# A hybrid decoder trunk on eight cores: three kinds of 128x128 turns moved from TensorE to the DMA queue, and four small shifts of order

## The chip, the cores and the metric

The kernel runs on the 8 cores of one Trainium2 chip. Each core has five engines that run side by side, each with its own in-order list of instructions: TensorE (PE; its weight loads are listed as PEld), VectorE (DVE), ScalarE (ACT), GpSimd (POOL) and SyncE (SP), which here only issues DMAs. They wait for each other on semaphores. The metric is the device time of the slowest core in microseconds. Each core does one prompt of 2048 tokens and 16 sample sequences of 4 tokens; the cores do not talk to each other.

## The reference

One layer, computed once, for a prompt and for samples (cut to what matters here):

```python
xn = _rmsnorm(h, norm_mix); proj = xn @ w_in            # q, fg, iv, og, ca, cg, 512 columns each
forget = lb + (1.0 - lb) * sigmoid(fg)
o, s_new = _hgrn2_scan(silu(q), 1.0 - forget, iv, log(forget), s0)   # 4 heads of 128 x 128
o_a = (_rmsnorm(o, hgrn_out_norm) * silu(og))
u = ca * sigmoid(cg)
z = depthwise_conv31(concat(buf0, u)) + bias
o_b = silu(layernorm(z))
h = h + concat(o_a, o_b) @ w_out
h = h + (silu(xn2 @ w_ffn_gate) * (xn2 @ w_ffn_up)) @ w_ffn_down     # xn2 = _rmsnorm(h, norm_ffn)
h = h + sigmoid(_rmsnorm(h, norm_ple) @ w_ple_gate) * (p_l @ w_ple_proj)
y = _rmsnorm(h, norm_final)
```

## The kernel before

All order is written out by hand, one list for each engine. The 2048 prompt tokens are 16 tiles of 128 (`i`), in four groups of four (`g` = 0 to 3); the 64 sample tokens are tile 16.

**Stage 1, mixing (to about 345 us).** For each group PE computes the input projection in chunks of 16 or 8 matmuls (`in_chunk`, names f, q, v, og, cg, ca). `turns_and_scores(g)` follows: `k_turn` turns the decayed keys `qk[:, h, 1, :]` of the four heads by 16 PE transposes into a PSUM bank pair, ACT's `k_out` copies them into `ks[:, h, 0, :]`, and `scores` multiplies keys and queries. `updates(g, c)` multiplies the turned keys with V, DVE's `state_step` carries the state from chunk to chunk, ACT's `Sb` casts it, and `out_tile` forms the heads' output. DVE scales that into `ctok` (`head_out`), and PE's `cat_turn(g, c)` turns it, four transposes each, into PSUM; DVE's `cat_out` scales it with the head norm's weights (`vec[:, 32:33]`) into `cat`. `out_proj` of group g-1 runs in the middle of group g, between `updates` and `out_tile`. The convolution (`conv`) reads `u` through a round trip to HBM (`store_u`, `load_u4` on SP). In group 0 `updates` stands between the ca chunks 1 and 2, in the others behind ca 3.

A layer norm over channels closes each group: PE's `norm_sums`, then ACT `mean_square`, DVE `variance`, `z_less_mean`, the decays of the next group (ACT `logs`, DVE `log_sums`, `qk_head`), DVE `z_scaled`, ACT `ln_out`, ACT `cg_act`. `scores` takes its PSUM banks from chunks that `og_act` and `cg_act` drain, as there are six banks and each `bank(...)` waits for the last reader of the tile before.

**Stage 2, FFN (to 675 us).** `unit(k)`, 110 of them, on PE, with the samples' mixing between the first ones; `k_turn_S` turns the samples' keys between `unit(4)` and `unit(5)`.

**Stage 3, down projection and per-layer gate (from 675 us).** For each tile i PE does `down(i, 0)`, `gates(i - 2)`, `down(i, 1)`, `turn3(i - 1)`. `turn3` is eight PE transposes of `xn3`, the normed tile that ACT's `h2_norm` writes (a Square with sum, POOL's `rstd`, then a Copy with scale). DVE's `x3_turned` multiplies the turned tile with the norm's weights (`vec[:, 16:24]`) into `xn3T`, which `gate_half` reads. `h2` adds the down projection, `gated`, `h3` and `out_y` finish the tile, and SP stores it and loads the next one (`load_hd(i + 4)`). The last tiles have their own written order: `h3_square(14)`, `sq_S(3)`, `gate(15)` on ACT, `out_y(14)`, `gain_S(3)`, `gated(15)` on DVE.

SP's list matters here: behind the loads of w_ca it issues `load_x(6)`, `load_x(7)`; at the end of group 1 it waits for `xn1(14)` to issue `load_x(16)`; at the end of group 2 it issues `load_x2`, four reads of 512 KB.

Of the kernel before, what the change touches and what calls it, by code (L numbers as in the profile page):

```python
# [10 lines left out]
D = 1024  # L11
# [100 lines left out]
def build_once(counts, places, places_t):  # L112
# [24 lines left out]
    nfin = din("nfin", [1, D])  # L137
# [95 lines left out]
    wpp = at("wpps", 99328, [128, 2, D], BF16)  # L233
    gfin = at("gfin", 107520, [128, D], F32)
# [86 lines left out]
    def sync(e):  # L321
# [58 lines left out]
        for g in range(NG):  # L380
            store_u(g, 0)
# [5 lines left out]
            if g == 0:  # L387
# [3 lines left out]
                load_u4(g, 3)  # L391
                load_x(10)
# [37 lines left out]
        def load_hist(g):  # L430
            if g < 2:
                e.wait_ge(*W("ct_ps", 15))
# [47 lines left out]
        for i in range(4):  # L480
            load_hd(i)
# [213 lines left out]
    def pe(e):  # L695
# [75 lines left out]
        def k_turn(g, pr):  # L771

            pk = tbank(("kt", g, pr), "kt", g, pr)
            for h in (2 * pr, 2 * pr + 1):
                e.wait_ge(*W("nk", g, h))
                for c in range(4):
                    ins = e.transpose(out=pk[:, (h % 2) * 512 + c * 128:(h % 2) * 512 + c * 128 + 128], in_=qk[:, h, 1, c * 128:c * 128 + 128], identity=ident_b[:])
            ins.then_inc(*N("kt_ps", g, pr))

# [9 lines left out]
        def updates(g, c):  # L789
# [4 lines left out]
            for h in H4:  # L794
                e.wait_ge(*W("kt", g, h // 2))
# [26 lines left out]

        def cat_turn(g, c):
            pk = tbank(("ct", g, c), "cat", g, c)
            e.wait_ge(*W("ctok", g, c, 3))
            for h in H4:
                ins = e.transpose(out=pk[:, 128 * h:128 * h + 128], in_=ctok[:, c, 128 * h:128 * h + 128], identity=ident_b[:])
            ins.then_inc(*N("ct_ps", 4 * g + c))
# [174 lines left out]
        def turns_and_scores(g):  # L1003
            k_turn(g, 0)
            k_turn(g, 1)
# [17 lines left out]
        in_chunk(0, "ca", 1)  # L1023
        for c in range(4):
# [3 lines left out]
        in_chunk(0, "ca", 2)  # L1028
        in_chunk(0, "ca", 3)
# [15 lines left out]
        for c in range(4):  # L1045
            cat_turn(0, c)
# [5 lines left out]
        for g in range(1, NG):  # L1052
# [49 lines left out]
            for c in range(4):  # L1102
                cat_turn(g, c)
# [17 lines left out]
        cat_turn(3, 0)  # L1121
        cat_turn(3, 1)
        unit(2)
        norm_sums(3)
        cat_turn(3, 2)
        cat_turn(3, 3)
        unit(3)
        norm_sums_gone(3)
        unit(4)
        k_turn_S()  # L1130
        unit(5)
# [49 lines left out]
        def gate_half(i, half):  # L1181
# [3 lines left out]
            e.wait_ge(*W("xn3T", i))  # L1185
# [33 lines left out]
        for i in range(15):  # L1219
# [4 lines left out]
            if i:  # L1224
                turn3(i - 1)
# [3 lines left out]
        turn3(14)  # L1229
# [13 lines left out]
    def act(e):  # L1243
# [35 lines left out]
        def sq_S(n):  # L1279
# [69 lines left out]
        def decays(g, h):  # L1349
# [4 lines left out]
            elif g:  # L1354
                e.wait_ge(*W("ct_ps", 4 * g - 1))
# [90 lines left out]
        k_out(0, 0)  # L1446
        k_out(0, 1)
# [26 lines left out]
        for g in range(1, NG):  # L1474
# [3 lines left out]
            if g < 3:  # L1478
                x_square(4 * g + 7)
# [5 lines left out]
            cg_act(g)  # L1485
            if g == 2:
# [3 lines left out]
            k_out(g, 0)  # L1490
            k_out(g, 1)
# [142 lines left out]
        def h2_norm(i):  # L1634
# [3 lines left out]
            if i >= 2:  # L1638
                e.wait_ge(*W("x3T_ps", i - 2))
# [651 lines left out]
```

## Time and profile before

| what | value |
|---|---|
| median of 3 runs | 927.41 us (926.63 to 930.39) |
| the profiled execution's own time | 925.66 us |
| its span on the slowest core (core 5) | 924.0 us (all cores 920.2 to 924.0) |
| PE busy, instructions | 886.1 us, 5791 |
| DVE, ACT, POOL busy | 436.1, 383.1, 163.1 us |
| PE busy in 18.4 to 102.6 us (first group's part) | 80.40 of 84.20 us |
| PE busy in 102.6 to 450.0 us (rest of mixing) | 337.21 of 347.40 us |
| PE busy in 450.0 to 889.2 us (FFN, down, gates) | 439.20 of 439.20 us |
| PE busy in 889.2 to 924.0 us (last tiles) | 25.28 of 34.80 us |

The profile page gives each engine's busy time and the costliest groups of instructions. The timeline lists one engine's instructions in order of time, neighbours of one kind merged; a merged row's duration overlaps the next row's start by the pipeline's depth, so the cost of a piece of PE's work is read from start to start.

### The profile page before, as it was taken

How to read it: one execution, taken by the hardware profiler on the slowest of the kernel's cores; microseconds unless marked ns; L12 is line 12 of the kernel's file. 1: busy time of each engine (PE TensorE's matmuls, PEld its weight loads, DVE VectorE, ACT ScalarE, POOL GpSimd, SP SyncE). 2: the span in 40 equal slices, each digit the busy share in tenths (PEclk: the TensorE clock that was granted, in tenths of full speed). 3: DMA queues.
4: the chain of work that ended last, by engine and by line, in shares of the span. 5: the costliest groups of instructions: out<-in, count | busy, mean ns of one | idle time of the engine just before them, and what ended most of it. 6: DMA issues, size and time to landing. Idle time of an engine off the chain costs nothing.

```text
span 924.0 us, 17029 instructions; the slowest of 8 cores (920.2 to 924.0 us)
## 1 busy us (share of the span) xinstructions
PE 886.1 (96%) x5791; PEld 460.4 (50%) x5791; DVE 436.1 (47%) x670; ACT 383.1 (41%) x679; POOL 163.1 (18%) x289
## 2 busy tenths in 40 slices
PE   3999999999999999999999999999999999999995
PEld 2454455445455544444764645646454444444463
DVE  3375587487566754597322211212213444444445
ACT  2674766685475556545321211111123333333323
POOL 6413103101300311232110000100011122121112
PEclk9998999999999999999999999999999999999998
DMA  9966637506667683953099860410641232332311
GB/s 184 157 158 143 108 70 227 163 13 167 184 79 167 167 225 101 192 149 92 13 146 168 120 92 1 63 30 1 91 103 32 68 97 71 75 95 52 97 61 58
DMA packets 70124, 98.81 MB, mean 107 GB/s; under 512 B 4363, under 2 KB 53131, under 8 KB 70025
## 3 DMA queue, kind: packets, MB, share of 16 engines
q1 hardware_dynamic: 40409, 68.33, 26.6%
q0 software_dynamic: 29632, 29.40, 23.1%
q8 instruction: 50, 0.82, 0.4%
q14 instruction: 33, 0.27, 0.1%
HBM read 100.83 MB, written 27.13 MB: 138 GB/s over the span
## 4 chain that ended last, share of the span: by engine, by line
PE 80%; DVE 7%; issue 5%; ACT 4%; DMA 2%; POOL 1%; DVEq 0%; ACTq 0%; SPq 0%; POOLq 0%
PE pg L879 31%; PE pg L1161 16%; PE pg L735 10%; PE pg L1187 6%; PE pg L852 4%; PE pg L767 3%; PE pg L1195 1%; PE pt L717 1%; DMA hist<-sc 1%; DVE L L1757 1%; PE pg L733 1%; PE pt L1178 1%; DMA hst<-xp 1%; ACT V L1246 1%; ACT L L1247 1%
## 5 line engine op out<-in xcount | busy, mean ns | idle before, releaser
L879 PE MATMUL pg<-xn2T,slot 128*128 128x512 bf16 (+1 forms) x1600 | 289.3, 342 | 0.0
L879 PEld LDWEIGHTS pg<-xn2T,slot 128*128 128x128 bf16 x1600 | 155.3, 98 | 128.9 <-issue 3.8
L1991 DVE TENSOR_TENSOR hid<-hid,pg 128x512 bf16<-128x512 bf16 (+1 forms) x110 | 65.3, 594 | 207.7 <-PE pg L879 202.2
L1161 PE MATMUL pg<-wdn,hid 128*128 128x512 bf16 x704 | 156.7, 379 | 0.0
L1246 ACT ACTIVATE hid<-pg 128x512 bf16<-128x512 f32 (+1 forms) x110 | 57.3, 521 | 220.9 <-PE pg L879 220.9
L1161 PEld LDWEIGHTS pg<-wdn,hid 128*128 128x128 bf16 x704 | 68.3, 98 | 79.3
L520 POOL TENSOR_SCALAR ss<-ss 128x1 f32<-128x1 f32 (+1 forms) x65 | 23.8, 366 | 376.1 <-ACT junk L1246 195.3
L735 PE MATMUL pg<-xnT_odd,win 128*128 128x512 bf16 x256 | 60.6, 392 | 2.6 <-DVE xnT_odd L1682 1.6
L2128 DVE TENSOR_TENSOR hd<-hd,pg 128x512 f32<-128x512 f32 x32 | 22.0, 688 | 82.3 <-PE pg L1161 82.3
L735 PE MATMUL pg<-xnT_even,win 128*128 128x512 bf16 x256 | 59.1, 388 | 1.9 <-DVE xnT_even L1682 1.5
L1187 PE MATMUL pg<-wpgs,xn3T 128*128 128x512 bf16 x256 | 60.5, 379 | 0.0
L852 PE MATMUL pg<-wout,cat 128*128 128x512 bf16 x256 | 56.4, 379 | 0.0
L2144 DVE TENSOR_TENSOR yb<-yb,pg 128x512 f32<-128x512 f32 x32 | 21.9, 687 | 44.4 <-ACT yb L1246 44.4
L735 PEld LDWEIGHTS pg<-xnT_odd,win 128*128 128x128 bf16 x256 | 24.9, 100 | 34.7 <-issue 9.1
L735 PEld LDWEIGHTS pg<-xnT_even,win 128*128 128x128 bf16 x256 | 25.0, 100 | 33.1 <-issue 5.9
L1246 ACT ACTIVATE yb<-pg 128x512 f32<-128x512 f32 x33 | 19.6, 596 | 50.7 <-PE pg L1187 48.3
L1187 PEld LDWEIGHTS pg<-wpgs,xn3T 128*128 128x128 bf16 x256 | 24.8, 98 | 29.6
L852 PEld LDWEIGHTS pg<-wout,cat 128*128 128x128 bf16 x256 | 24.8, 98 | 28.9
L522 POOL TENSOR_TENSOR ss<-ss,mhalf 128x1 f32<-128x1 f32 (+1 forms) x65 | 36.7, 564 | 10.0 <-POOL ss L520 0.8
L1246 ACT ACTIVATE xn<-hd 128x1024 bf16<-128x1024 f32 x16 | 16.9, 1057 | 46.9 <-DVE hd L2128 46.9
L717 PE MATMUL pt<-ident_b,xtok 128*128 128x128 bf16 (+1 forms) x264 | 20.7, 229 | 14.0 <-DVE xtok L1841 12.9
L1246 ACT ACTIVATE ybj<-hd 128x1024 bf16<-128x1024 f32 x16 | 16.9, 1056 | 36.1 <-DVE hd L2150 32.6
(254 smaller groups left out, 1118.7 us busy)
## 6 DMA issues: line engine op xcount, KB each, us to landing
u<-uds SPq DMA_DIRECT2D x64, 135.0 KB, 3.5
hst<-xp SPq DMA_DIRECT2D x16, 512.0 KB, 7.2
h1s<-hst SPq DMA_DIRECT2D x16, 512.0 KB, 3.8
hd<-h1s SPq DMA_DIRECT2D x16, 512.0 KB, 5.7
yp<-yb SPq DMA_DIRECT2D x15, 512.0 KB, 3.8
xst<-xp SPq DMA_DIRECT2D x11, 512.0 KB, 6.7
win<-w_in POOLq DMA_DIRECT2D x5, 1024.0 KB, 24.6
slot<-wg POOLq DMA_DIRECT2D x5, 1024.0 KB, 13.1
```

Source lines behind the costliest of these rows:

```text
L520: e.tensor_scalar(out=ss[:r, n, i:i + 1], in0=ss[:r, n, i:i + 1], scalar1=1.0 / D, scalar2=EPS, op0=ALU.mult, op1=ALU.add).then_inc(*N("ms ...
L522: e.tensor_tensor(out=ss[:r, n, i:i + 1], in0=ss[:r, n, i:i + 1], in1=mhalf[:r, 0:1], op=ALU.pow).then_inc(*N("rs%d" % n, i))
L717: ins = e.transpose(out=pk[:, k * r:(k + 1) * r], in_=xtok[:r, at_, k * 128:(k + 1) * 128], identity=ident_b[:r, :r])
L735: ins = e.matmul(bk[:], lhsT=w[:, k, 128 * n:128 * n + 128], rhs=xnT_of(g)[:, k, :], start=(k == 0), stop=(k == 7))
L767: ins = e.matmul(bk[32 * b:32 * b + 32, :], lhsT=diag[:, c, 8 * b + m, :], rhs=u4[:, c % 2, b, 4 * m:4 * m + 512], start=(m == 0), stop=(m ...
L852: ins = e.matmul(bk[:], lhsT=lhs, rhs=wout[:, half, k, :], start=(k == 0), stop=(k == 7))
L879: ins = e.matmul(bk[:, :cn], lhsT=w[:, k, 128 * n:128 * n + 128], rhs=xn2T[min(col, 3)][:, k, c0 - 512 * min(col, 3):c0 - 512 * min(col, 3 ...
L1161: ins = e.matmul(bk[:], lhsT=hid[:, k, tok(i)], rhs=wd[:, k, 512 * half:512 * half + 512], start=(k == 0), stop=(k == 21))
L1187: ins = e.matmul(bk[:], lhsT=xn3T[:, i % 2, k, :], rhs=wpg[:, half, k, :], start=(k == 0), stop=(k == 7))
L1246: return e.activation(out=out, in_=in_, func=func, scale=scale, **more)
L1991: e.tensor_tensor(out=h_, in0=h_, in1=B.at(("ff", k_, 1))[:, :cn], op=ALU.mult).then_inc(*N("hid", k_))
L2128: e.tensor_tensor(out=hd[i % 4][:r, sl], in0=hd[i % 4][:r, sl], in1=B.at(("dn", i, half))[:r, :], op=ALU.add).then_inc(*N("h2", i, half))
```

## The change

- The keys of all groups are turned by four DMA transposes on SP's queue (`turn_k`), straight into `ks`; `k_turn` and `k_out` go. `updates` waits for their landing. In SP's list they stand at the head of each group.
- The heads' output is turned by four DMA transposes (`turn_cat`), straight into `cat`; `cat_turn` goes. `cat_out` now scales `cat` in place, and stands in the next group, behind `conv_in(g, 1)`; for group 3 it stays where it was.
- `xn3` of tiles 0 to 14 is turned by one DMA transpose each (`turn_x3`), straight into `xn3T`. The norm's weights are applied before, by DVE's new `h2_norm` (one multiplication of the f32 tile with the row scale and the broadcast weights `gple`, a new load), in the place of ACT's Copy and of DVE's `x3_turned`.
- `x_square(4g + 7)` of ACT moves behind `cg_act`, and `x_norm(4g + 7)` of DVE behind `cat_out`; in PE's list ca 2 and 3 move ahead of the transposes, in group 0 ahead of `updates` too (with DVE's `conv_in(0, 2)` and `(0, 3)`).
- `k_turn_S` moves behind `unit(5)`. In the last tiles `out_y(14)` moves behind tile 15's `h3`, `gain_S(3)` between its halves, and `sq_S(3)` behind its first sigmoid.

```diff
+        def turn_k(g):
+            e.wait_ge(*W("nk", g, 3))
+            for h in H4:
+                e.dma_start_transpose(out=ks[:, h, 0, :].rearrange("p (c t) -> p c t", t=128), in_=qk[:, h, 1, :]).then_inc(*Dm("kt_in%d" % (h // 2), g, h))
+
+        def turn_cat(g, cs):
+            for c in cs:
+                e.wait_ge(*W("ctok", g, c, 3))
+                if g == 0 and c == 0:
+                    e.wait_ge(*W("xn1", 7))
+                elif g:
+                    e.wait_ge(*W("out_ps", 4 * g - 1, 1))
+                e.dma_start_transpose(out=cat[:, :, 0, 128 * c:128 * c + 128], in_=ctok[:, c, :]).then_inc(*Dm("ct_in", g, c))
...
         for g in range(NG):
+            turn_k(g)
             store_u(g, 0)
...
                 load_u4(g, 3)
+                turn_cat(0, range(4))
                 load_x(10)
...
+            turn_cat(g, range(2))
+            turn_cat(g, (2, 3))
             load_h(i0 + 4)
...
+        def turn_x3(i):
+            e.wait_ge(*W("xn3", i))
+            if i >= 2:
+                e.wait_ge(*W("pg_ps", i - 2, 1))
+            e.dma_start_transpose(out=xn3T[:, i % 2, :, :], in_=xn3[i % 2][:]).then_inc(*Dm("x_in%d" % (i % 2), "x3", i))
...
             if i + 4 < NT:
                 load_hd(i + 4)
+            if i + 2 < 15:
+                turn_x3(i + 2)
...
         def updates(g, c):
...
-                e.wait_ge(*W("kt", g, h // 2))
+                if h % 2 == 0:
+                    e.wait_ge(*W("kt_in%d" % (h // 2), g, h + 1))
...
         turns_and_scores(0)
         in_chunk(0, "ca", 0)
         in_chunk(0, "ca", 1)
+        in_chunk(0, "ca", 2)
+        in_chunk(0, "ca", 3)
         for c in range(4):
             updates(0, c)
         transposes(4, "xT", "xnT")
         transposes(5, "xT", "xnT")
-        in_chunk(0, "ca", 2)
-        in_chunk(0, "ca", 3)
...
         unit(4)
+        unit(5)
         k_turn_S()
-        unit(5)
...
             down(i, 1)
-            if i:
-                turn3(i - 1)
...
         def cat_out(g, c):
-            e.wait_ge(*W("ct_ps", 4 * g + c))
...
+            e.wait_ge(*W("ct_in", g, 3))
+            sl = cat[:, :, 0, 128 * c:128 * c + 128]
+            e.tensor_scalar(out=sl, in0=sl, scalar1=vec[:, 32:33], scalar2=None, op0=ALU.mult, op1=ALU.bypass).then_inc(*N("cat", g, c))
...
+        def h2_norm(i):
+            e.wait_ge(*W("rs2", i))
+            e.wait_ge(*W("ss2", i))
+            e.wait_ge(*W("h2", i, 1))
...
+            e.scalar_tensor_tensor(out=xn3[i % 2][:], in0=hd[i % 4][:], scalar=ss[:, 2, i:i + 1], in1=gple[:], op0=ALU.mult, op1=ALU.mult).then_inc(*N("xn3", i))
...
-        out_y(14)
-        gain_S(3)
         for half in range(2):
             gated(15, (half,))
...
+                gain_S(3)
...
         mean_S(3)
+        out_y(14)
```

## Rows read from the trace of the kernel before

**Rows 1.** The page, busy time of each engine, its share of the span, instructions.
```profile
PE 886.1 (96%) x5791; PEld 460.4 (50%) x5791; DVE 436.1 (47%) x670; ACT 383.1 (41%) x679; POOL 163.1 (18%) x289
```
**Rows 2.** Busy time by stretch: us, then busy and instructions by engine, clock, DMA, GB/s.
```profile
675.40:889.20 213.80, 213.80 (x1078) 100.35 (x1076) 87.68 (x99) 66.56 (x100) 39.80 (x73) 1.00 0.30 78
```
**Rows 3.** Timeline of PE in stage 3: start, duration, instructions (one tile's cycle).
```profile
708.51 0.61 PE L1178 MATMUL pt<-ident_b,xn 128*128 128x128 bf16 x8
708.95 4.91 PE L1161 MATMUL pg<-wdn,hid 128*128 128x512 bf16 x22
...
722.77 0.61 PE L1178 MATMUL pt<-ident_b,xn 128*128 128x128 bf16 x8
```
**Rows 4.** Timeline of POOL in stage 3, the second instruction of that tile's rstd.
```profile
712.06 0.55 POOL L522 TENSOR_TENSOR ss<-ss,mhalf 128x1 f32<-128x1 f32 x1
```
**Rows 5.** Timeline of PE, group 1, turns of the heads' output.
```profile
169.28 0.62 PE L827 MATMUL pt<-ident_b,ctok 128*128 128x128 bf16 x8
170.53 0.78 PE L827 MATMUL pt<-ident_b,ctok 128*128 128x128 bf16 x8 [0.62 <-DVE cat L1813]
171.14 3.62 PE L735 MATMUL pg<-xnT_even,win 128*128 128x512 bf16 x16
```
**Rows 6.** Timeline of PE around key turns (L777), scores (L785), ca chunks, updates (L796).
```profile
127.08 0.87 PE L785 MATMUL pg<-qk 128*128 128x128 bf16 x8 [0.89 <-ACT z L1246]
...
135.75 1.06 PE L796 MATMUL pg<-V,ks 128*128 128x128 bf16 x16
...
205.18 3.61 PE L735 MATMUL pg<-xnT_even,win 128*128 128x512 bf16 x16
...
213.89 1.06 PE L796 MATMUL pg<-V,ks 128*128 128x128 bf16 x16
...
286.28 1.06 PE L777 MATMUL pt<-ident_b,qk 128*128 128x128 bf16 x16
```
**Rows 7.** Timeline of DVE (last z_scaled), then of ACT (cg_act), group 1.
```profile
124.75 0.69 DVE L1829 TENSOR_TENSOR z<-z,lnA 128x512 f32<-128x512 f32 x1
...
126.25 2.04 ACT L1246 ACTIVATE z<-pg 128x512 f32<-128x512 f32 x4
```
**Rows 8.** Timelines of SP, ACT, DVE and PE in group 0.
```profile
56.44 0.80 SPq L329 DMA_DIRECT2D xst_b<-xp  x2
...
62.60 1.06 ACT L1246 ACTIVATE junk<-xst_b 128x1024 bf16<-128x1024 f32 x1 [0.15 <-DMA xst_b<-xp]
...
62.69 0.69 DVE L1784 TENSOR_SCALAR Y<-pg 128x512 f32<-128x512 f32 x1
...
74.50 6.43 PE L735 MATMUL pg<-xnT_odd,win 128*128 128x512 bf16 x16 [1.58 <-DVE xnT_odd L1682]
```
**Rows 9.** SP ahead of the key turns of groups 2 and 3: issue, instructions of one line, landing.
```profile
203.40 0.58 SPq L329 DMA_DIRECT2D xst<-xs  x1
...
L372 SPq DMA_DIRECT2D xn2T<-x2s x4: 587/1098/4217, 269.6 to 278.5; - x4
...
DMA to landing us min/median/max: 8.3/11.4/14.3
```
**Rows 10.** The page, DMA issues: KB each, median us from issue to landing.
```profile
u<-uds SPq DMA_DIRECT2D x64, 135.0 KB, 3.5
...
hist<-sc SPq DMA_DIRECT2D x4, 240.0 KB, 8.0
```
**Rows 11.** Groups of DVE: cat_out of before (busy us, mean ns).
```profile
L1813 DVE TENSOR_SCALAR cat<-pt,vec 128x512 bf16<-128x512 bf16 x16 | 7.0, 479 | 6.7 <-PE pt L827 6.7
```
**Rows 12.** Timeline of PE at the samples' key turn.
```profile
345.79 0.38 PE L908 MATMUL pt<-ident_b,nkS 128*64 128x128 bf16 x4 [1.27 <-DVE nkS L2087]
```
**Rows 13.** Timeline of DVE in the last tiles.
```profile
911.96 1.28 DVE L2158 SCALAR_TENSOR_TENSOR yb<-hd,ss,gfin 128x1024 f32<-128x1024 f32 x1 [0.92 <-POOL ss L522]
913.16 0.69 DVE L1719 TENSOR_TENSOR hd<-hd,vec 128x512 f32<-128x512 f32 x1
...
919.71 1.41 DVE L2216 SCALAR_TENSOR_TENSOR yb<-hd,ss,gfin 128x512 f32<-128x512 f32 x2
```

More of the change, by code:

```diff
@@ L233, in build_once @@
     wpp = at("wpps", 99328, [128, 2, D], BF16)
+    gple = at("gple", 103424, [128, D], F32)
     gfin = at("gfin", 107520, [128, D], F32)
@@ L431, in load_hist @@
             if g < 2:
-                e.wait_ge(*W("ct_ps", 15))
+                e.wait_ge(*W("ct_in", 3, 3))
             else:
@@ L478, in load_hd @@
             e.dma_start(out=hd[i % 4][:, 0:512] if i == 16 else hd[i % 4][:], in_=h1sT if i == 16 else h1s[tok(i), :]).then_inc(*Dm("hd_in%d" % (i % 4), i))
-        for i in range(4):
-            load_hd(i)
+        def turn_x3(i):
[3 more added lines that the diff above has]
+            e.dma_start_transpose(out=xn3T[:, i % 2, :, :], in_=xn3[i % 2][:]).then_inc(*Dm("x_in%d" % (i % 2), "x3", i))
+        load_hd(0)
+        load_hd(1)
+        e.dma_start(out=gple[:], in_=nple.partition_broadcast(128)).then_inc(*Dm("gfin"))
+        load_hd(2)
+        load_hd(3)
+        turn_x3(0)
+        turn_x3(1)
         for i in range(15):
@@ L769, in conv @@
             B.drop(("cv", g, c))
[L771 to L778, printed above, removed]
         def scores(g, h):
@@ L821, in ln_stat @@
             e.matmul(ln_sum(g, 2), lhsT=ones_b[:], rhs=lnsq[:, c, :], start=(c == 0), stop=(c == 3)).then_inc(*N("ln_use", g, c))
[L823 to L828, printed above, removed]
         def out_proj(i):
@@ L1228, in pe @@
         down_S()
-        turn3(14)
         down(15, 1)
@@ L1485, in act @@
             cg_act(g)
+            if g < 3:
+                x_square(4 * g + 7)
             if g == 2:
@@ L1905, in dve @@
                     x_norm(4 * g + 6)
-                    x_norm(4 * g + 7)
             if g == 0:
@@ L1916, in dve @@
                 scores_out(0, 3)
+                conv_in(0, 2)
+                conv_in(0, 3)
                 state_step(0, 0)
@@ L1936, in dve @@
                 x_norm(9)
-                for c in range(4):
-                    cat_out(0, c)
                 continue
@@ L1945, in dve @@
             conv_in(g, 1)
+            for c in range(4):
+                cat_out(g - 1, c)
+            if g < 3:
+                x_norm(4 * g + 7)
+            conv_in(g, 2)
+            conv_in(g, 3)
             if g < 3:
@@ L1948, in dve @@
                 x_turned(4 * g + 7)
-            conv_in(g, 2)
-            conv_in(g, 3)
             if g == 3:
@@ L1976, in dve @@
             x2_turned(i0 + 3)
-            for c in range(4):
-                cat_out(g, c)
             if g == 1:
@@ L2160, in dve @@
         for i in range(15):
+            if i:
+                h2_norm(i - 1)
             h2(i, 0)
@@ L2170, in dve @@
         h_ = hd[0][:, 0:512]
+        h2_norm(14)
         h2(15, 0)
@@ L2182, in dve @@
         gain_S(2)
+        h2_norm(15)
         e.wait_ge(*W("pg_ps", 14, 1))
```

65 lines of the change are left out of this document (16 added, 49 removed).

## The prediction

> **What bounds the kernel now.** I read the page's busy times first: PE is busy 886.1 of 924.0 us [rows 1]. A high busy share alone proves nothing, so I cut the span by stage. From 450 to 889 us PE never waits; the stretch from 675.4 to 889.2 shows 213.80 busy in 213.80 [rows 2]. There any PE instruction taken out shortens the run by its start-to-start time, as long as nothing else comes late. In mixing (18 to 450 us) PE is idle some 14 us of 432, in small waits, so the next view was PE's timeline around each removed turn, with the question which wait ends last there. Last came SP's list, as every turn now has a place in it.
>
> **The x3 turns.** The eight transposes of a tile take from 708.51 to 708.95, so 0.44 us, and PE's cycle is 14.26 us, from turn to turn, without a gap [rows 3]. Fifteen tiles: 15 x 0.44 = 6.6 us less. What is late next? Count from the end of down(i, 1), D = 708.51. POOL's rstd ends at 712.06 + 0.55 = D + 4.1 [rows 4]. h2_norm on DVE is like out_y, one f32 pass of 1024 with a row scale and a broadcast row: 1.28 us [rows 13], so xn3 is there at D + 5.5. The gates that read it stand behind one whole cycle, 13.8 without its turns, and one more half of down, 4.7 (708.95 to 713.7, its 4.91 less the overlap) [rows 3]: D + 18.5. The DMA turn thus has 13 us. Ahead of it on SP are y's store and load_hd, which wait for out_y(i - 2), itself done about when h2(i, 1) is; behind it is the store 14 us later. DVE gains one pass of 1.28 and loses one of about the same; ACT loses its Copy. The turn is hidden unless it takes over 13 us. What no row shows is the price of a DMA turn. Bounds from the nearest rows: 135 KB copies land 3.5 us after issue, 240 KB with short pieces 8.0 [rows 10]. 256 KB by either is under 9. Nothing of the 6.6 is given back.
>
> **The heads' output.** In group 1 the turns take from 169.28 to 171.14, 1.86 us, since the second eight wait 0.62 for DVE [rows 5]; groups 0 and 2 have the same pattern: 3 x 1.86 = 5.6. Group 3 has two blocks of eight with other work between, 0.9. The new turn's result is wanted only in the next group's out_proj, over 40 us later; scaling in place costs DVE four more passes behind conv_in(g, 1) there. The PSUM form takes 479 ns [rows 11]; from SBUF I take 0.3 each, bounds 0.2 and 0.48. With x_norm they push state_step back, whose banks out_proj wants, so PE may lose between 0 and 1.9 in groups 1 and 2; since three out_proj tiles stand between, I take 0.4 each: +0.8. In group 3 the in-place scaling wants a landing some 8 us ahead of its place: nothing.
>
> **The keys.** One block of 16 turns is 0.89 us. Each group has its own answer. **Group 1:** the scores' third head waits 0.89 us, until ACT has drained cg [rows 6], and ACT could not start that before 126.25, behind ln_out(3), which needs DVE's z_scaled(3), done at 125.4 [rows 7]. That chain starts from norm_sums and holds no turn. Taking the 16 turns out only lengthens the wait: 0. Moving x_square ahead or behind changes nothing either, as ACT then waits for DVE. **Group 2:** the same chain, but from there to updates it took 8.71 us (205.18 to 213.89), against 7.80 in group 1 (127.95 to 135.75) [rows 6]; the difference is k_out coming late behind tile 16's square. It goes: -0.9. **Group 3:** turns at 286.28 with no wait behind them [rows 6]: -0.9. For these three the DMA has time: group 1's keys are all written ahead of z_scaled, so before 124.75 [rows 7], and wanted at 135.75, at least 11 us; group 2's turn stands behind load_x(16), issued at 203.40 [rows 9], so at 204 and wanted at 213, 9 us; group 3's stands behind load_x2, whose last read is issued at 278.5 and lands no sooner than 8.3 us later, 286.8 [rows 9], and is wanted behind the scores and four ca chunks, 0.9 + 6.9 behind 286.28, so at 294, 7 us.
>
> **Group 0 is where it gets tight.** SP issues x6 and x7 at 56.44, when w_ca has landed [rows 8]; the keys' turns come right behind, at 57.3, and their data behind 1 MB in the same queue, which lands at 62.5 (ACT's second square) [rows 8]. PE does the four ca chunks, 6.9 us (7.80 less 0.89), from 56.45, and stands at updates at 63.4. Four turns of 128 KB behind that take 3.0 us at the rate of x6 and x7 (1 MB in 6.1 us, its landing included, 0.76 per 128 KB), perhaps 1.5 with the fixed part taken off, and 17 us by the slowest row (240 KB in 8.0 us [rows 10], so 4.3 per 128 KB, one after another). I take 2.5, nearest to the transfer that runs just ahead in the same queue: keys at 65.0, a stall of 1.6. Also the cover between updates and f is gone: from the first state step at 62.69 to f at 74.50 it is 11.8 us, of which 1.2 were conv_in and 0.5 a wait [rows 8]; so f starts some 10.5 after the keys, 75.5. Net for group 0: +1.0, its own 0.89 included.
>
> **The rest.** The samples' key turn loses its wait of 1.27 [rows 12], as unit(5) covers it: -1.3. In the last tiles out_y(14), 1.28 less overlap, and gain_S(3), 0.6, stood ahead of tile 15's products [rows 13] on the way to the last pass at 919.71; ACT, POOL and the last pass move with them: -1.7 of 1.8. Decays now wait for the last head turn instead of ct_ps, long landed: 0. gple's load stands ahead of hd2 and has 13 us: 0.
>
> **Sum.** -6.6 - 5.6 - 0.9 + 0.8 - 0.9 - 0.9 + 1.0 - 1.3 - 1.7 = -16.1. Against the profiled execution's own 925.66: 909.6. The median of the runs stands 1.75 above that, so 911.3.
>
> **The Trainium skill against this.** Its page "VectorE: DVE Perf Modes", The three transpose paths, has a 128x128 turn at 1309 ns by DMA and 390 ns by TensorE. Here the trace shows TensorE at 0.055 us each in a row of eight, so the page's comparison is even worse for the DMA; by its figure one group's 16 blocks would be 21 us, an estimate, if they follow one another. "Advanced Engine Details and Errata", X-Bar Transpose, says on the contrary that turning DMAs are as fast as plain ones. No row decides between them.
>
> **Rivals.** (1) **The turns are slow and do not overlap.** Let t be the time of one group's four turns once the queue is free. PE then stalls t - 0.9 in group 0, t - 11 in group 1, t - 9 in 2, t - 7 in 3. The gain without any stall is 16.1 + 1.6 = 17.7, so the kernel gets slower where 4t - 27.9 passes 17.7, from t = 11.4 on (2.9 us a turn). At the upper bound of 17: 16 + 6 + 8 + 10 = 40 less 17.7 = +22, 949.7. For it: no DMA turn is in the trace, and short pieces double a landing [rows 10]. Against: DMA is mostly idle in these stretches, and four issues in a row overlap. In x3 it stays hidden either way. (2) **Middling turns,** t of 8 to 10: stalls of 7 to 9 in group 0 instead of 1.6, and up to 4 in groups 2 and 3: 917 to 923. (3) **The mixing stage keeps its pace:** the ACT and DVE chain from norm_sums to scores, which already makes group 1's turns worthless, also swallows the heads' turns. Then only x3, the sample turn and the end stay: 6.6 + 1.3 + 1.7 less 1.0 and 0.8: 919.6. Against: the chain starts from norm_sums, and the heads' turns stand ahead of it. (4) **A turn blocks SP,** so that it does not do what it says: it holds the queue while other engines wait for u's round trip; conv(0, 0) has some 16 us there, so a few us at most: about 915.
>
> **How the numbers follow.** Forecast (906 to 916) 0.58; rival 2, 0.12; rival 3, 0.10; rival 4, 0.05; rival 1, 0.15, of which two thirds over 932. The range from 907 to 925 leaves out most of rival 1 and a little below. Half a per cent, 4.6 us, is about what a measurement of this kernel can tell from no change. Faster by more (under 922.8): the forecast, rivals 3 and 4 and over half of 2, 0.80; same 0.07, the rest of 2 and the near edge of 1; slower 0.13, the rest of 1.
>
> **What would show it.** Right: PE's cycle in stage 3 at 13.8 us with no wait at the gates; no turns of qk and ctok on PE, and one block of turns of xn3; group 1's scores waiting about 2 us for ACT; updates of group 0 waiting 1 to 2 us for a DMA and no others; the last DVE pass 1.7 us nearer PE's last gates. Wrong: updates waiting on a DMA in groups 1 to 3 (rival 1), out_proj waiting for state_step by more than 0.5 us (the in-place scaling dearer than taken), or a longer gap at norm_sums (rival 3).

## The result, and the profile after

| | before | changed |
|---|---|---|
| median (lowest to highest, 4 runs each) | 927.40 us (926.63 to 930.39) | 917.56 us (916.73 to 918.12) |
| ratio, 95% interval | | 0.989 (0.9875 to 0.9905) |
| profiled execution's own time | 925.66 us | 917.77 us |
| mean span of its eight cores | 922.65 us | 914.02 us |

The kernel is 9.8 us faster by the medians; 16.1 were forecast. In some executions the cores of one die run at a lower clock and the time is some per cent longer; all ratios here leave these out. The page after, busy time of each engine, granted clock in 40 slices, DMA packets:

```profile
PE 870.0 (95%) x5462; PEld 448.3 (49%) x5543; DVE 436.7 (48%) x671; ACT 357.8 (39%) x655; POOL 155.2 (17%) x289
...
PEclk9996999999999999999999999999999999999999
...
DMA packets 103514, 107.43 MB, mean 117 GB/s; under 512 B 37627, under 2 KB 86395, under 8 KB 103417
```

PE's busy time fell by 16.1 us against [rows 1] (a few matmul records are missing after), by chance the gain forecast; the time fell by less, so PE idles or runs at a lower clock somewhere. The 6 in the fourth slice (69 to 92 us) was 8 before. Who waited for whom on PE's side (us in total, times, longest):

```profile
PE pg L811 <- ACT z L1253: 4.5, 2, 2.3
PE pg L921 <- POOL dgS L605: 3.4, 1, 3.4
PE pg L823 <- DMA ks<-qk: 2.5, 2, 1.9
PE pt L752 <- ACT xtok L1253: 2.4, 2, 2.0
```

The keys' landing (L823 is `updates`) holds PE 2.5 us, in group 0 only. The scores (L811) wait for ACT in groups 1 and 2, 2.3 us where [rows 6] had 0.89 (four of the eight cores wait 1.5 in group 1).

**A ledger by stretch.** For each of the eight cores I took from PE's timeline the start of the scores of group 0 and of `norm_sums` of groups 0 and 3, in both profiles, and averaged. The forecast's terms are sorted into the same stretches:

| stretch, mean of eight cores | before | changed | difference | forecast |
|---|---|---|---|---|
| start to scores(0), the keys' turns in it | 56.63 | 56.44 | -0.2 | -0.9 |
| scores(0) to norm_sums(0) | 42.65 | 45.59 | **+2.9** | 0.0 |
| norm_sums(0) to norm_sums(3) | 234.69 | 231.83 | **-2.9** | -5.2 |
| norm_sums(3) to the end | 588.68 | 580.17 | -8.5 | -10.0 |
| sum | 922.65 | 914.02 | -8.6 | -16.1 |

One pair of profiles is not exact to tenths: among the kernels below, the second stretch differs by up to 1.1 us and the third by up to 0.7 us where their code is the same. The start shows it too. Over the seven kernels here that turn group 0's keys on PE `scores(0)` starts at 57.1 us, over the seven that leave them to DMAs at 56.2: the 0.9 of the forecast, where this one pair shows 0.2.

**Stage 3 did what was forecast.** Timeline of PE over one tile's cycle, then the window of the whole stage, then SP's turn and PE's first gates of one tile:

```profile
703.55 9.66 PE L1171 MATMUL pg<-wdn,hid 128*128 128x512 bf16 x43
713.05 1.89 PE L1197 MATMUL pg<-wpgs,xn3T 128*128 128x512 bf16 x8
...
717.36 2.97 PE L1171 MATMUL pg<-wdn,hid 128*128 128x512 bf16 x12
...
675.71:906.47 230.76, 229.30 (x1284) 108.99 (x1305) 104.11 (x118) 56.87 (x98) 34.24 (x81) 1.00 0.38 94
...
699.40 1.24 SPq L506 DMA_TRANSPOSE xn3T<-xn  x1
```

703.55 to 717.36 is 13.81 us against 14.26 in [rows 3], without a wait at the gates (L1197). The turn issued at 699.40 is read at 713.05, 13.65 us later; it lands after 3.4.

**Group 0 did not.** Timelines of SP, PE, then the window of its slow stretch, all of the slowest core (6):

```profile
57.75 6.09 SPq L372 DMA_TRANSPOSE ks<-qk  x4
...
66.65 0.27 PE L823 MATMUL pg<-V,ks 128*128 128x128 bf16 x2 [1.88 <-DMA ks<-qk]
67.59 1.93 PE L823 MATMUL pg<-V,ks 128*128 128x128 bf16 x14 [0.67 <-DMA ks<-qk]
69.31 1.91 PE L752 MATMUL pt<-ident_b,xtok 128*128 128x128 bf16 x16
73.22 1.01 PE L752 MATMUL pt<-ident_b,xtok 128*128 128x128 bf16 x8 [2.00 <-ACT xtok L1253]
...
80.57 6.00 PE L770 MATMUL pg<-xnT_odd,win 128*128 128x512 bf16 x15 [1.96 <-DVE xnT_odd L1677]
...
70.50:74.50 4.00, 2.00 (x20) 1.76 (x19) 3.79 (x6) 3.30 (x4) 0.00 (x0) 0.50 0.68 157
```

Four turns hold SP's issuing for 6.09 us, the last being issued from 62.5 on, and the last key lands at 67.5, not at 65.0. Then PE waits twice more, and the granted clock of 70.5 to 74.5 us is 0.50, the 1.2 GHz level of the two (1.2 and 2.4 GHz): the f products start at 80.57 us, forecast 75.5, and take 6.0 us. They took 6.43 on the slowest core of before too [rows 8]. On core 5 of the changed kernel they take 3.61, at a granted clock of 1.00:

```profile
77.97 3.61 PE L770 MATMUL pg<-xnT_odd,win 128*128 128x512 bf16 x16 [1.58 <-DVE xnT_odd L1677]
```

The slowest core is not typical for the keys. On the mean of the eight cores the last key lands 9.2 us behind the start of `scores(0)`, near the forecast's 9.4 (65.0 less 55.6, its start of the scores), and PE waits 1.2 us for keys. Which of these is cause, and what else is lost in groups 1 and 2, is the question of the experiments.

### The profile page after: what moved, and what is told of

It is laid out like the page before. It is cut to its first block, busy times and chain, and to the rows that moved or that the text cites. A ratio compares the mean times of both kernels' runs of the same rounds, so it can differ in the third digit from the quotient of the medians.

```text
span 916.2 us, 16392 instructions; the slowest of 8 cores (911.4 to 916.2 us)
## 1 busy us (share of the span) xinstructions
PE 870.0 (95%) x5462; PEld 448.3 (49%) x5543; DVE 436.7 (48%) x671; ACT 357.8 (39%) x655; POOL 155.2 (17%) x289
## 2 busy tenths in 40 slices
DMA packets 103514, 107.43 MB, mean 117 GB/s; under 512 B 37627, under 2 KB 86395, under 8 KB 103417
## 4 chain that ended last, share of the span: by engine, by line
PE 78%; DMA 9%; DVE 4%; issue 4%; ACT 3%; POOL 1%; SPq 1%; DVEq 0%; ACTq 0%; POOLq 0%
PE pg L899 30%; PE pg L1171 16%; PE pg L770 8%; PE pg L872 6%; PE pg L1197 6%; DMA win<-w_in 4%; PE pg L802 3%; DMA slot<-wu 2%; PE pt L752 1%; PE pg L1205 1%; DMA hist<-sc 1%; DMA hst<-xp 1%; PE pg L768 1%; PE pg L835 1%; PE pg L838 1%
## 5 line engine op out<-in xcount | busy, mean ns | idle before, releaser
L1171 PE MATMUL pg<-wdn,hid 128*128 128x512 bf16 x688 | 153.1, 379 | 0.8
L555 POOL TENSOR_SCALAR ss<-ss 128x1 f32<-128x1 f32 (+1 forms) x65 | 14.6, 224 | 378.4 <-ACT junk L1253 195.0
L770 PE MATMUL pg<-xnT_odd,win 128*128 128x512 bf16 x245 | 58.6, 392 | 3.8 <-DVE xnT_odd L1677 2.0
L1197 PE MATMUL pg<-wpgs,xn3T 128*128 128x512 bf16 x250 | 59.7, 379 | 0.4 <-issue 0.2
L1197 PEld LDWEIGHTS pg<-wpgs,xn3T 128*128 128x128 bf16 x256 | 24.8, 98 | 29.6
L2129 DVE SCALAR_TENSOR_TENSOR xn<-hd,ss,gple 128x1024 bf16<-128x1024 f32 x16 | 20.6, 1285 | 25.9 <-POOL ss L557 25.9
```

The costliest lines, as they stand in the source:

```text
L770: ins = e.matmul(bk[:], lhsT=w[:, k, 128 * n:128 * n + 128], rhs=xnT_of(g)[:, k, :], start=(k == 0), stop=(k == 7))
L1171: ins = e.matmul(bk[:], lhsT=hid[:, k, tok(i)], rhs=wd[:, k, 512 * half:512 * half + 512], start=(k == 0), stop=(k == 21))
L1197: ins = e.matmul(bk[:], lhsT=xn3T[:, i % 2, k, :], rhs=wpg[:, half, k, :], start=(k == 0), stop=(k == 7))
```

## The experiments

Each ratio is against the kernel before, on the same chip, with its 95% interval; before took 926.2 to 927.3 us in them. The stretches are means of the eight cores' profiles, read as in the ledger.

| kernel | ratio (interval) | scores(0) to norm_sums(0) | norm_sums(0) to (3) |
|---|---|---|---|
| changed | 0.9890 (0.9875 to 0.9905) | 45.59 | 231.83 |
| x3_only | 0.9917 (0.9904 to 0.9931) | 43.69 | 235.06 |
| x3_cat | 0.9847 (0.9829 to 0.9866) | 40.21 | 231.73 |
| g0_pe | 0.9859 (0.9841 to 0.9877) | 40.16 | 232.52 |
| cat_early | 0.9897 (0.9884 to 0.9911) | 44.90 | 232.53 |
| old_order | 0.9828 (0.9811 to 0.9846) | 40.10 | 229.01 |
| g3_keys | 0.9821 (0.9806 to 0.9835) | 40.77 | 229.41 |
| keys_first | 0.9872 (0.9857 to 0.9887) | 44.05 | 232.28 |
| g0_order | 0.9891 (0.9876 to 0.9906) | 43.26 | 232.30 |
| filled | 0.9909 (0.9895 to 0.9923) | 46.67 | 232.50 |
| first_old | 0.9827 (0.9813 to 0.9841) | 41.84 | 229.38 |
| x3_twice | 0.9893 (0.9879 to 0.9907) | 45.52 | 232.11 |
| new_order_pe | 0.9859 (0.9840 to 0.9879) | 40.64 | 232.13 |

**The parts one by one.** `x3_only` is the kernel before with `turn_x3`, `gple`, `h2_norm` on DVE and the new tail:

```diff
-            e.wait_ge(*W("xn3T", i))
+            e.wait_ge(*(W("xn3T", i) if i == 15 else W("x_in%d" % (i % 2), "x3", i)))
...
-            if i:
-                turn3(i - 1)
```

> The kernel before with the x3 part of the change alone (x3 of tiles 0 to 14 turned by DMAs, the gain applied before the turn, the new order of the tail); keys and heads' output are turned on TensorE as before. Theory A (the shortfall against the forecast comes from the keys of group 0 and from groups 1 and 2): the two profiles put -6.9 us on stage 3 and -1.3 us on the tail behind it, so 919.2 us, -8.2 against before, and the stages ahead of 675 us are as before. Rival B (the shortfall is spread: small packets and later starts slow every stage): part of it shows here already, 921 us or more. A third answer would be under 918, if stage 3 gained more than the profile shows.

Ratio 0.9917, -7.7 us: theory A. From norm_sums(3) to the end the cores' mean fell from 588.68 to 581.38 us, -7.3.

`x3_cat` adds `turn_cat` and the scaling in place; keys and orders are those of before (against the changed kernel):

```diff
-            turn_k(g)
...
+                k_turn(g, 0)
+                k_turn(g, 1)
```

> The x3 part and the heads' turns by DMAs, all keys turned on TensorE and the work of each group in the order of the kernel before. Theory A: the heads' turns take 2.0 us out of each of groups 0 to 2 (three stretches measured -2.2, -2.0, -2.0), group 3 with its turns and the later sample turns some -2.5, and the cat scaling in place gives back up to 1 us in each of groups 1 and 2: -6.5 to -8.5 against the x3 part alone, so 911 to 913 us, below the changed kernel's 917.6. Rival B (the cost is in the DMA turns in general, not in the keys): the gain of the heads' turns is lost again and the time is 917 or more.

Ratio 0.9847, -14.2 us, so -6.5 for the heads' turns: A, and under the changed kernel. The stretch from the first conv of a group to its norm_sums went from 19.97 to 18.06 us in group 0 and from 25.95 to 23.97 in group 2.

`g0_pe` is the changed kernel, with group 0's `k_turn`, `k_out` and old order:

```diff
-            turn_k(g)
+            if g not in (0,):
+                turn_k(g)
...
-        in_chunk(0, "ca", 2)
-        in_chunk(0, "ca", 3)
         for c in range(4):
             updates(0, c)
         transposes(4, "xT", "xnT")
         transposes(5, "xT", "xnT")
+        in_chunk(0, "ca", 2)
+        in_chunk(0, "ca", 3)
```

> The changed kernel, but with group 0's keys turned on TensorE and group 0 in its old order (inputs ca 2 and 3 behind the transposes of x4 and x5); groups 1 to 3 keep their keys on DMAs. Theory A (group 0 alone lost 4.7 us where +1.0 was forecast): 913 us, -4 to -5 against the changed kernel. Rival B (group 0 is cheap on the slowest core and the loss is elsewhere): 916 to 917.6. Against the kernel with the x3 part and the heads' turns it tells what the keys of groups 1 to 3 bring: -1.8 by my forecast's terms (-0.9 in groups 2 and 3), about 0 to +1 by the profile, which shows group 1 at 0 and group 2 at +0.8.

Ratio 0.9859: -2.9 us against the changed kernel by the ratios, -4.1 by the mean span (909.96 against 914.02). Group 0 takes 40.16 us and not 45.59; with the 0.89 of its turns, which lie ahead of the scores, 41.05. So group 0's keys and order cost 4.5 us. The second half of the expectation is answered too: with the keys of groups 1 to 3 on DMAs norm_sums(0) to (3) is 232.52, with all keys on PE 231.73. This pair differs in the order of groups 1 and 2 as well; `new_order_pe` below has the same order and all keys on PE, and takes 232.13 at the same ratio. The keys bring nothing in this order.

**The states of groups 1 and 2.** `cat_early`:

```diff
             scores_out(g, 1)
+            for c in range(4):
+                cat_out(g - 1, c)
             conv_in(g, 0)
...
             conv_in(g, 1)
-            for c in range(4):
-                cat_out(g - 1, c)
```

> The changed kernel with the four scalings of cat moved ahead on VectorE, into the 2.8 us in which it waits for the first ca input, in front of the first conv input instead of behind the second. Theory A (the states of groups 1 and 2 start 1.4 us later behind the updates because of this work, and the outputs' tiles wait for them): state 0 starts 1.1 us earlier, each of groups 1 and 2 gains 0.7 to 1.1 us, and the time is 915.5 to 916.2 us. Rival C (the outputs' tiles would wait for another thing, or the moved x norm is what delays the states): 917.2 to 918.

Ratio 0.9897: no gain, theory A fell. Updates to conv in group 1 stayed at 14.82 us (13.38 before). Timeline of DVE in group 1, core 6:

```profile
140.32 0.69 DVE L1743 SCALAR_TENSOR_TENSOR u<-z,pg 128x512 bf16<-128x512 f32 x1 [1.04 <-PE pg L770]
140.93 2.35 DVE L1677 TENSOR_TENSOR xnT_even<-pt,vec 128x1024 bf16<-128x1024 bf16 x2
143.19 0.68 DVE L1785 TENSOR_TENSOR Yg<-Y,gm 128x512 f32<-128x512 f32 x1
```

The cat passes had stood ahead of a wait for PE's last ca chunk; moved, they only lengthen it. What stands between that chunk and the first state step is the pair of x_turned, 2.35 us. That pair came there by the new order, which suggested `old_order`: g0_pe with groups 1 and 2 in the order of before.

```diff
-            in_chunk(g, "ca", 2)
-            in_chunk(g, "ca", 3)
             if g < 3:
                 transposes(4 * g + 6, "xT", "xnT")
                 transposes(4 * g + 7, "xT", "xnT")
+            in_chunk(g, "ca", 2)
+            in_chunk(g, "ca", 3)
```

> As the last kernel with group 0's keys on TensorE and the keys of groups 1 to 3 on DMAs, but with groups 1 and 2 in the order of the kernel before: the transposes of the next x tiles ahead of inputs ca 2 and 3, x's second square and scaling early. Between scores and updates TensorE has the same work, so the keys' turns have the same cover. Theory A (the new order is the cost: it puts 2.4 us of turning x on VectorE just behind the last ca input and so the states 1 to 1.4 us later): updates to first conv falls from 14.7 and 15.1 us to 13.7 in groups 1 and 2, the time is 2 to 3 us under that kernel, 911.5 to 912.5. Rival B (keys landing late are the cost): it stays at 914 to 915, with a wait for the keys at the updates.

Ratio 0.9828, -2.9 us against g0_pe: A. Updates to conv fell from 14.81 to 13.71 us in group 1 and from 15.12 to 13.94 in group 2, and nothing waits for keys. The stretch from norm_sums(0) to (3) lost 3.5 us, more than these 2.3. Scores to updates fell by 0.6 us in group 1 (12.21 to 11.58) and 0.8 in group 2 (13.36 to 12.54), and that is the granted clock. Both blocks are PE in group 2 of old_order, the first of core 1, the second of core 3:

```profile
199.82 0.87 PE L823 MATMUL pg<-qk 128*128 128x128 bf16 x8 [2.50 <-ACT z L1270]
200.68 5.30 PE L773 MATMUL pg<-xnT_even,win 128*128 128x512 bf16 x16
...
210.17 1.06 PE L837 MATMUL pg<-V,ks 128*128 128x128 bf16 x16
...
196.71:210.17 13.46, 10.86 (x66) 5.39 (x65) 9.82 (x17) 4.91 (x9) 0.87 (x3) 0.87 0.40 93
...
200.01 0.87 PE L823 MATMUL pg<-qk 128*128 128x128 bf16 x8 [2.49 <-ACT z L1270]
200.88 3.61 PE L773 MATMUL pg<-xnT_even,win 128*128 128x512 bf16 x16
...
208.67 1.06 PE L837 MATMUL pg<-V,ks 128*128 128x128 bf16 x16
...
196.91:208.67 11.76, 9.16 (x65) 4.96 (x64) 9.64 (x16) 4.90 (x9) 0.87 (x3) 1.00 0.43 100
```

The same 16 matmuls behind the same 2.5 us wait take 5.30 us on one core and 3.61 on the other; granted clock 0.87 and 1.00, scores to updates 13.46 and 11.76. Three of the eight cores paid that 1.7 us here and one 1.1, none in group 1; in g0_pe three did in group 1, and in group 2 all eight took 13.3 to 13.5. With the wait of 0.9 us of before [rows 6] all eight took 10.1 to 10.2 in group 1.

`new_order_pe` is x3_cat with the new order of groups 1 and 2 (the diff above reversed, with x_square and x_norm late); group 3 has no transposes of x there, so its order is the same in both.

> The x3 part and the heads' turns by DMAs, all keys on TensorE, as in the run that gave 913.2 us by its ratio; only the order inside groups 1 and 2 (and ca 2 and 3 in group 3) is the changed kernel's: inputs ca 2 and 3 ahead of the transposes of x, x's second square and scaling late. It asks whether the new order costs by itself or only together with the keys' DMAs. Theory A (by itself: turning x stands right ahead of the states on VectorE): updates to first conv 14.7 to 15.1 us in groups 1 and 2 and not 13.6 and 13.8, so 915.5 us. Rival B (the late square and scaling give back on ACT and VectorE ahead of the scores what they cost behind them, here too, as the chain to cg is the longer one): the time stays at 913 to 914.

Ratio 0.9859, 914.3 us, nearer to B; the intervals of this kernel and x3_cat overlap, so the profile says more: updates to conv is 14.66 and 15.08 us, as A has it, but scores to updates in group 2 fell from 11.54 to 10.21, as B has it; norm_sums(0) to (3) is 232.13 against 231.73. So the new order costs 0.4 us with keys on PE, which is within the scatter, and 2.9 to 3.5 with keys on DMAs (keys_first against first_old, g0_pe against old_order), about 1.4 of these 3.5 by the clock.

`g3_keys` is x3_cat with `turn_k(3)` alone.

> The kernel with the x3 part and the heads' turns by DMAs (913.2 by its ratio), with the keys of group 3 alone on DMAs too. Its profile against the one with keys of groups 1 to 3 on DMAs gives group 1 0.0, group 2 +2.35, group 3 -0.9 us for the keys. Theory A: only group 3 gains, -0.9, so 912.3 us. Rival B (one group's four turns cost more than the transposes, as they do in group 2): 914 or more.

Ratio 0.9821, the lowest; A's sign, but 2.4 us and not 0.9 (the intervals of this kernel and x3_cat just overlap; norm_sums(0) to (3) fell by 2.3). The gap from norm_sums(2) to the scores fell from 33.64 to 32.75 us, the 0.89 of the turns. The other 1.1 is between updates and conv of group 3, 15.35 to 14.27, and it is in the updates themselves: from their start to `out_proj` 2.72 us with these keys on PE and 1.74 without. Before and changed kernel, core 5:

```profile
295.91 1.16 PE L796 MATMUL pg<-V,ks 128*128 128x128 bf16 x8
297.34 1.37 PE L796 MATMUL pg<-V,ks 128*128 128x128 bf16 x8 [0.28 <-issue]
298.73 10.52 PE L852 MATMUL pg<-wout,cat 128*128 128x512 bf16 x48
...
295.58 1.64 PE L823 MATMUL pg<-V,ks 128*128 128x128 bf16 x16
297.18 10.52 PE L872 MATMUL pg<-wout,cat 128*128 128x512 bf16 x48
```

With keys on PE the 16 products take 2.82 us, in the changed kernel 1.60. The edit that moves the keys also takes every second wait out of `updates` (one for each head before, one for each pair after). No run changes the waits alone, so which of the two this 1.1 belongs to is open.

**Group 0.** `keys_first` moves the turns on SP:

```diff
+        turn_k(0)
         e.wait_ge(*W("w_ca"))
         load_x(6)
         load_x(7)
         for g in range(NG):
-            turn_k(g)
+            if g:
+                turn_k(g)
```

> The changed kernel with group 0's four turns of the keys issued ahead of the wait for the ca weights and of the loads of x6 and x7, which they stood behind. The first turn can go at about 56 us and not 57.8. Theory A (the updates of group 0 wait for keys that queue on the sync engine, and TensorE's granted clock drops behind that wait): the wait of 2.5 us at the updates falls to 0.8 us, the granted clock of 66 to 81 us rises from 0.50-0.89 over the cores, and the time is 1.7 to 3 us lower, 914.5 to 916; x6 and x7 land 5 us later, at about 67 us, still ahead of their use at 70.5. Rival B: x6 and x7 now come late and give the gain back: 917 to 919.

Ratio 0.9872, -1.7 us against the changed kernel's ratio: A's time, at its small end. SP's timeline, core 2:

```profile
53.67 5.24 SPq L372 DMA_TRANSPOSE ks<-qk  x4
59.01 1.76 SPq L330 DMA_DIRECT2D xst_b<-xp  x2
```

The turns leave 4.1 us earlier, not 1.8; no wait for keys is left on any core. But A's clock did not come back (66 to 81 us: 0.66 to 0.77); on core 2 PE now waits 3.9 us for x_turned at the transposes of x6.

`g0_order` puts ca 2 and 3 back behind the transposes of x4 and x5 (the diff of g0_pe's second part), keys still by late DMAs.

> The changed kernel, keys of group 0 by DMAs, but inputs ca 2 and 3 of group 0 behind the transposes of x4 and x5 as before, so that they no longer cover the keys' turns. Theory A (the wait for the keys sets this stretch): the wait at the updates grows by the 3.6 us of these two inputs to about 6 us, the 2.0 us wait at the transposes of x6 goes, net +1.5 to +2 and a lower clock behind the longer idle: 919 to 921 us. Rival B (cover doesn't matter, since both orders hold the same work and the same waits): 917.6.

Ratio 0.9891: as B says, and A is wrong in sign. The wait for keys did grow (4.5 us on the slowest core), and yet group 0 got shorter, 43.26 against 45.59 us on the mean of the cores. The ratio, which goes by the slowest core, shows nothing of it. PE only waits elsewhere.

`filled` is the changed kernel with more work: `filler` issues that many products of a weight chunk with itself, which nothing reads; nine more stand ahead of the transposes of x6.

```diff
+            if g == 0 and c == 0:
+                filler(bk, 9)
             for h in H4:
                 if h % 2 == 0:
+                    if g == 0 and c == 0 and h == 2:
+                        filler(bk, 6, 256)
```

> The changed kernel with work that nothing reads put on TensorE just ahead of two waits of group 0: nine 128x512 products (1.9 us) before the first wait for the turned keys and six of 256 columns (0.65 us) before the second, and nine 128x512 (1.9 us) before the transposes of x6. They stand where TensorE otherwise idles 1.9, 0.7 and 2.0 us, so they cost nothing if the waits are as long as in the profile. Theory A (part of group 0's loss is the granted clock, 0.50 from 70.5 to 80.6 us behind these waits on the slowest core): the granted clock of 66 to 81 us rises towards 1.00, the matmuls from 66.7 to 86.5 us run at their full pace (the f products take 3.5 us and not 6.0), and the time falls by 2 to 3 us, to 914 or 915. Rival B (the landing of the keys and the chain through ACT and VectorE set this stretch whatever the clock): no change, 917 to 918.

Ratio 0.9909: no gain, A fell. Timeline of PE, core 4:

```profile
66.69 0.82 PE L817 MATMUL pg<-win 128*128 128x256 bf16 x6
67.34 0.94 PE L833 MATMUL pg<-V,ks 128*128 128x128 bf16 x14
...
73.08 0.61 PE L752 MATMUL pt<-ident_b,xtok 128*128 128x128 bf16 x8 [1.96 <-DVE xnT_odd L1689]
```

The mean granted clock of 66 to 81 us over the cores rose from 0.71 to 0.86, the updates ran at full pace, and PE then stood at the next transposes. From the first state step to the f products it took 12.2 us with the filler and without it, so up to there the clock does not set the pace. But the run leaves two things open. The filler outlasted the waits: the first state step came 1.35 us later behind `scores(0)` (11.25 against 9.90). And it did not reach the f products, which six of eight cores still ran at the lower level (seven without it). What A hoped to gain there was not put to the test.

`first_old` joins keys_first with the old order in groups 0 to 2; all turns stay on DMAs.

> All turns stay on DMAs; only orders are changed against the changed kernel: group 0's keys are turned ahead of the loads of x6 and x7, and in groups 0 to 2 TensorE, VectorE and ACT keep the order of the kernel before (transposes of x ahead of inputs ca 2 and 3). Theory A (two causes that add: queueing of group 0's keys, worth 2.6 us by the run that moved them, and the new order in groups 1 and 2, worth 2.2 to 3.6 us by the run that undid it): 911 to 912.5 us. Rival B (without the new order group 0 waits for its keys again, as the cover is gone): 914 or more, with a wait for keys of 3 us or more at group 0's updates.

Ratio 0.9827: A. With g0_order, keys_first and the changed kernel it makes a square for group 0. In the totals the place in SP's list is worth 1.4 to 1.5 us and the order 2.2 to 2.3, as if they added. PE's timeline, cut at the first state step, the f products and the first conv, shows that this sum is partly chance (us, mean of eight cores; the last column counts the cores that needed over 4 us from f to conv, where the others took 3.3 to 3.7):

| kernel | keys of group 0 | order | scores(0) to state step | to f | to conv(0, 0) | to norm_sums(0) | slow at f |
|---|---|---|---|---|---|---|---|
| before | PE | old | 6.38 | 12.05 | 4.25 | 19.97 | 3 |
| g0_pe | PE | old | 6.44 | 12.13 | 3.53 | 18.05 | 0 |
| changed | late | new | 9.90 | 12.22 | 5.41 | 18.05 | 7 |
| keys_first | first | new | 8.87 | 12.20 | 4.93 | 18.05 | 6 |
| g0_order | late | old | 9.28 | 12.18 | 3.74 | 18.05 | 1 |
| first_old | first | old | 7.29 | 12.25 | 4.25 | 18.05 | 3 |
| filled | late | new | 11.25 | 12.17 | 5.20 | 18.05 | 6 |

- **The first state step** waits for whichever is later, the keys or the ca chunks ahead of `updates`. Moving the keys is worth 1.0 us in the new order and 2.0 in the old, the order 0.6 with late keys and 1.6 with early ones: these do not add.
- **From there to f** it is 12.0 to 12.3 us in every kernel of this document, whatever the order and the clock.
- **From f to conv** the clock decides. On core 6 of the changed kernel the granted clock is 0.56 there, on core 5 1.00. In the new order of group 0 30 of 40 cores were slow there, in the old 20 of 72. By these counts the order brings the low clock more often than not; why one core is slow and another is not they do not say.

Against g0_pe the changed kernel's group 0 thus loses 3.5 us ahead of the first state step and 1.9 at f by the clock; less the 0.89 of PE's turns, that is the 4.5.

**Slack of x3.** `x3_twice` waits for each turn's landing and makes it again.

> The changed kernel with every turn of x3 made twice, the second one issued when the first has landed, so that x3 is there 3.4 to 4 us later and the sync engine is held as long. In the profile a turn is issued at 699.40 us and its first reader starts at 713.05 us, 13.65 us later, for a landing of 3.4 us. Theory A (the turns of x3 lie wholly beside the down products): no change, 917.2 to 918. Rival B (they are near the path, or they delay the stores of y and the loads of h behind them): 0.3 us or more for each of 15 tiles, 922 us or more.

Ratio 0.9893, the changed kernel's. Stage 3 took 230.92 us from its start to the last sums on the mean of the cores, as in the changed kernel: A. A turn two landings long is still hidden.

**What beats both.** g3_keys, old_order and first_old run at 0.982 to 0.983, 6 us under the changed kernel, with intervals clear of its own; among the three nothing is told apart.

## Why the prediction was right or wrong

Right in sign, with the time inside the range (907 to 925), but outside the forecast's own bracket (906 to 916): the gain was 6 us too large. Rival 2's figures (917 to 923) hold the result, for another reason than slow landings.

- **x3: right.** 15 x 0.44 = 6.6; stage 3 lost 6.7 on the mean of the cores (237.62 to 230.92), and the doubled turns show the cover. The last tiles gave less: the last sums to the end went from 10.91 to 9.94 us, -1.0 against -1.7.
- **Heads' turns: right.** 1.86 forecast; first conv to norm_sums lost 1.9 in group 0, 2.1 in group 1 and 1.9 in group 2 (x3_cat: 1.9, 1.3 and 2.0). That the mixing stage keeps its pace (rival 3) did not happen.
- **In-place scaling, +0.4 in each of groups 1 and 2: priced high enough; the order beside it was left out.** Updates to conv grew by 1.46 and 1.29 us (13.38 to 14.84, 13.68 to 14.97). The scaling itself costs 0.2 and 0.1 (x3_cat, 13.60 and 13.81); the new order brought the rest, as old_order without it has 13.71 and 13.94. In it x_turned stands between the last ca chunk and the states. I had put the new order of groups 1 and 2 at nothing, without a reason.
- **Keys, group 1 "0", group 2 -0.9.** In group 1 the ACT wait grew from 0.9 to 2.3 us on four cores, by what the turns took with the wait between them, as said. I had not counted that a wait of 2.2 to 2.5 us can be followed by a lower clock. Norm_sums(1) to updates(2) grew by 0.5 us (39.53 to 40.06), with seven of eight cores at the lower clock. By old_order against x3_cat the keys of groups 1 to 3 do bring 2.7 us in the old order, but 2.3 of it came with group 3 alone (g3_keys).
- **Keys, group 3: right for the turns, -0.8 to the scores, and then luck.** Updates to conv fell by another 1.2 us (15.30 to 14.11), which no term of the forecast has. By groups, from each norm_sums to the next, the forecast was -1.5, -2.4 and -1.3 and the mean of the cores gave -0.4, -0.1 and -2.4. Groups 1 and 2 missed by more than the ledger's one line shows.
- **Group 0, +1.0: the step that failed.** It measured +4.5 (45.59 less 41.05, both with the heads' turns out). The landing was not the miss: 67.5 and not 65.0 holds for the slowest core, where SP issues each turn in 1.3 to 1.9 us, but the mean of the cores is the forecast's. The miss is "f starts some 10.5 after the keys", where 1.2 of conv_in and 0.5 of a wait were taken off the 11.8 of before. It took 12.2 us from the first state step and 12.9 from the last key. Taking those 1.7 out shortened nothing. On core 6 the path went from the state steps by ACT's copies of x6 and x7 (70.47, 72.04) and PE's turning of x6 and x7 (73.22, 77.60) to DVE's last x_turned (78.72), and the ca chunks had only filled PE's time beside it. With them moved, PE waits there instead. The second part is a term that I had at nothing: the f products ran at the lower clock on seven cores, where before had three (f to conv 4.25 to 5.41).
- **Sample turn: -1.3, right.** The wait of [rows 12] is in x3_only's profile, 1.3 us, and gone in those with unit(5) ahead; from norm_sums(3) to the end x3_cat is 1.4 under x3_only, with half of group 3's heads' turns (0.4) in it, so 1.0 is left for the sample turn.
- **Rivals.** No group but 0 waits for keys (rival 1). SP did get blocked (rival 4), 5 to 6 us for four turns; it shows in the keys themselves.

Left open: 1.5 us between norm_sums(3) and the end, where the forecast had -10.0 and -8.5 came. Of it 0.7 is in the last tiles; the rest is ahead of stage 3, a stretch that differs by up to 1 us between cores and profiles of equal code, with a wait of 0.6 for FFN weights in the changed kernel's. Why one core's clock falls behind a wait of 2.5 us and another's does not was not settled either.

**The Trainium skill.** "VectorE: DVE Perf Modes", The three transpose paths, has 1309 ns for a 128x128 turn by DMA. Here an x3 turn, eight such blocks, landed in 3.4 us, 0.43 us a block, so figures for single blocks do not add; the ranking holds, since TensorE's eight took 0.44 us together. "Advanced Engine Details and Errata", X-Bar Transpose, says such DMAs are as fast as regular ones. Landing in the changed kernel, KB and median us where listed:

```profile
u<-uds SPq DMA_DIRECT2D x64, 135.0 KB, 3.1
...
hd<-h1s SPq DMA_DIRECT2D x16, 512.0 KB, 4.2
...
ks<-qk SPq DMA_TRANSPOSE x16, 3.6
cat<-ctok SPq DMA_TRANSPOSE x16, 3.1
xn3T<-xn SPq DMA_TRANSPOSE x15, 3.4
```

A key turn (128 KB) takes 3.6 us and the 135 KB copy 3.1: by landing the trace agrees within 0.5 us. By issue it does not: 1.2 to 1.3 us of SP for each turn, against 0.4 to 0.9 for each of the two x loads of 512 KB (0.8 us for both in the changed kernel, 1.76 in keys_first).

## What to carry to other kernels

Price a turn by DMA by its issue on the queue's engine as well as by its landing, and issue it ahead of loads that are wanted later. An instruction moved to cover a wait has its own readers: ask what now stands between it and the step that the others wait for; here the moved ca chunks put the first state step 0.6 to 1.6 us later than the old order did. Taking work off TensorE ahead of a wait for another engine is not free of charge: the wait grows, and the matmuls behind it can run at the lower clock. Before two causes are said to add, cut the stretch where the next engine takes over: totals that fitted here hid parts that did not.

## What the runs showed of the hardware

- SP's queue is held 1.2 to 1.3 us by a DMA turn, whether of four blocks or of eight, and up to 2.1 behind other transfers. All 16 turns of the keys, then group 0's four; duration in ns min/median/max, then the landing:

```profile
L372 SPq DMA_TRANSPOSE ks<-qk x16: 1202/1266/2141, 57.7 to 292.1; - x16
DMA to landing us min/median/max: 2.4/3.6/8.3
...
L372 SPq DMA_TRANSPOSE ks<-qk x4: 1332/1358/1888, 57.7 to 62.5; - x4
DMA to landing us min/median/max: 5.0/6.4/8.3
```

- Ahead of the loads group 0's four landed in 2.5 us (median) on the slowest core of first_old. Over all cores it was 3.9 us ahead of the loads (first_old) and 4.9 behind them (changed). Packets under 512 B went from 4363 to 37627, and the 135 KB copies still landed in 3.1 us, against 3.5 before [rows 10].
- Behind equal waits of 2.5 us for ACT, four cores reached group 2's updates in 11.8 us and four in 12.9 to 13.5, the latter at the lower granted clock on the core shown. Over all profiles here, counting groups 1 and 2 of each core, the matmuls behind a wait of 2.2 to 2.5 us ran at the slower pace in 85 of 140 cases, and in none of 84 behind a wait of 0.8 to 1.5. In group 2 it was 55 of 56 in the new order and 7 of 16 in the old.
